# Hybrid decoder block on eight cores: forget gates with tokens on partitions, and a shifted timetable of the mixers

## The diff under test

The gates are computed with tokens on partitions. A part is now a whole block of 1024 tokens (four parts, `gate` j = 0 to 3). The product takes 128 tokens of x as weights and the 8 columns of `wff` as moving operand: 64 products of 8 columns. DVE adds the bias (`gz`), ACT does exponential and logarithm over 128x64 (`ge`), DVE splits the logarithms into three bf16 parts (`gs`). PE sums over tokens (`cum`) by 30 products, of 8 to 88 columns: a triangle of ones sums within 128 tokens, ones sum whole tiles. DVE adds what earlier blocks carry (`gc`), makes the biases and splits a block's own part of them (`gb`); four transpositions (`turn`) and one copy bring those to heads on partitions. The table's phases are unchanged but for these; ticks are now written out for each of the first four bundles and for the later ones.

```
-                    for c in range(NCH):
-                        mm = e.matmul(pt[0:96, :], wff[:, c, :], xb[b % 2][:, c, :], start=(c == 0), stop=(c == NCH - 1))
...
+                    for k in range(2):
+                        once(e, x_in[k], j)
+                        for t in range(4):
+                            i = 32 * k + 8 * t
+                            for c in range(NCH):
+                                mm = e.matmul(pt[:, i:i + 8], xb[k][:, c, 128 * t:128 * t + 128], wff[:, c, :], start=(c == 0),
+                                              stop=(c == NCH - 1))
...
+                def pe_gate_sums(e, j):
+                    pt = take(e, ("cum", j), carried, j)
+                    once(e, cst_in)
+                    e.wait_ge(*split.past(j))
+                    for g in range(3):
+                        e.matmul(pt[:, 0:88], cst[:, C_TO:C_TO + 128], Lg[:, g].rearrange("p t h -> p (t h)"), start=(g == 0), stop=False,
+                                 skip_group_check=True)
+                    for g in range(3):
+                        for i in range(8):
+                            last = 11 if i < 3 else 10 if i == 3 else 9
+                            e.matmul(pt[:, 8 + 8 * i:8 * last], ones_1[:],
+                                     Lg[:, g, i, :].unsqueeze(1).broadcast_to([128, last - i - 1, 8]), start=False, stop=False,
+                                     skip_group_check=True)
+                        mm = e.matmul(pt[:, 80:88], cst[:, C_NL:C_NL + 128], Lg[:, g, 3, :], start=False, stop=(g == 2),
+                                      skip_group_check=True)
+                    mm.then_inc(*cum_ps(j))
...
+                def dve_gate(e, j):
+                    e.wait_ge(*gate_ps.past(j))
...
+                def dve_split(e, done, j, src, hi, mid, lo, r):
+
+                    e.tensor_copy(out=hi, in_=src).then_inc(*done("hi", j))
+                    e.wait_ge(*done.past("hi", j))
+                    e.tensor_tensor(out=r, in0=src, in1=hi, op=ALU.subtract).then_inc(*done("r", j))
...
+                def dve_decays_turned(e, j):
+                    e.wait_ge(*t_ps.past(j))
+                    e.tensor_copy(out=F2[j][:], in_=pb[bank_of["turn", j]][0:96, 0:512]).then_inc(*t_sb(j))
...
+    {('k', 0): 28, ('vi', 0, 0): 29, ('vi', 0, 1): 31, ('f', 0): 33, ('k', 1): 35, ('vi', 1, 0): 37,
+     ('vi', 1, 1): 38, ('q',): 40, ('f', 1): 42, ('qr',): 44, ('g',): 46},
...
+    wff = w_in[:, 1536:1544]
...
+            sel[32 * g + h, 128 * h:128 * h + 128] = -8.0
```

More of the change, by code:

```diff
@@ L30 @@
 PP_CW = 59
-PP_N = 191
+PP_BF = 191
+PP_N = 199
 C_TRI = 0
@@ L35 @@
 C_HH = 384
-C_N = 386
+C_TO = 386
+C_NL = 514
+C_N = 642
 NPT = 8
+HOLD = {}
+CHAIN = [("lg", "g"), ("s1", "fs"), ("s2", "s1"), ("s3", "s2"), ("s4", "s3"), ("kf", "s4"), ("sum", "s4"), ("tails", "sum"),
+         ("ends", "sum"), ("mids", "tails"), ("tail_e", "tails"), ("kd", "tail_e"), ("e_neg", "mids"), ("e_pos", "e_neg"),
+         ("ktl", "e_neg"), ("qt", "e_pos"), ("qe", "qt")]
+RANK = {'gate': 1, 'turn': 1, 'k': 1, 'vi': 1, 'q': 1, 'f': 1, 'hp': 1, 'qr': 1, 'g': 1, 'T': 1, 'sc': 1, 'st': 1,
+        'o': 1, 'ss': 1, 'ot': 1, 'hs': 1, 'hv': 1, 'ht': 1}
@@ L386, in mix @@
-                do(t, "fin")
-                FILLS = ("gate", "turn", "k", "vi", "q", "f", "hp", "qr", "g", "T", "sc", "st", "o", "ss", "ot", "hs", "hv", "ht")
-                for t in plan:
-                    plan[t] = sorted(plan[t], key=lambda ph: ph[0] in FILLS)
+                plan, bank_of = timetable()
                 TICKS = range(min(plan), max(plan) + 1)
@@ L404, in take, with once @@
                     return ps[b]
+                seen = set()
+                def once(e, signal, *event):
+                    if (signal, event) not in seen:
+                        seen.add((signal, event))
+                        e.wait_ge(*signal.past(*event))
                 def go(e, phases, t):
@@ new lines, in pe_gate @@
+                def pe_gate(e, j):
+                    pt = take(e, ("gate", j), gate_z, j)
+                    once(e, wff_in)
+                    for k in range(2):
[5 more added lines that the diff above has]
+                                              stop=(c == NCH - 1))
+                    mm.then_inc(*gate_ps(j))
@@ L569, in pe_key, with pe_decays_turned @@
+                def pe_decays_turned(e, j):
+                    take(e, ("turn", j), t_sb, j)
+                    pt = pb[bank_of["turn", j]]
+                    e.wait_ge(*fsplit.past(j))
+                    for t in range(4):
+                        mm = e.transpose(pt[0:96, 128 * t:128 * t + 128], Fs[:, t].rearrange("p g h -> p (g h)"), ident)
+                    mm.then_inc(*t_ps(j))
                 def pe_key(e, n, k):
@@ L703, in pe_sums @@
                         e.wait_ge(*kdT_sb.past(n))
+                        for i in range(4):
+                            once(e, proj, "vi", n, i // 2, i % 2)
                     for s in ((0, 2), (4, 6), (8,))[k]:
@@ new lines, in dve_gate_split, with dve_gate_sums @@
+                def dve_gate_split(e, j):
+                    e.wait_ge(*gate_log.past(j))
+                    if j:
+                        e.wait_ge(*cum_ps.past(j - 1))
+                    dve_split(e, split, j, gz[:], Lg[:, 0, 0:8, :], Lg[:, 1, 0:8, :], Lg[:, 2, 0:8, :], gr[:])
+                def dve_gate_sums(e, j):
+                    e.wait_ge(*cum_ps.past(j))
+                    pt = bank("cum", j)[:, 0:88].rearrange("p (t h) -> p t h", h=8)
+                    if j:
+                        e.wait_ge(*carried.past(j - 1))
+                    e.tensor_tensor(out=ck[:, 8 * j:8 * j + 8, :], in0=pt[:, 0:8, :], in1=carry[:].unsqueeze(1).broadcast_to([128, 8, 8]),
+                                    op=ALU.add).then_inc(*ckd(j))
+                    for q in range(2):
+                        e.tensor_tensor(out=cqh[:, 2 * j + q, :], in0=pt[:, 10 - q, :], in1=carry[:], op=ALU.add).then_inc(*ckd(("q0", "q")[q], j))
+                    e.wait_ge(*ckd.past("q", j))
+                    e.tensor_tensor(out=carry[:], in0=pt[:, 8, :], in1=carry[:], op=ALU.add).then_inc(*carried(j))
@@ L1026, in dve_sum @@
                         e.wait_ge(*e_cum.past(n - 1))
+                        e.wait_ge(*ends.past(n - 1))
                     else:
@@ L1774, in rows_of @@
         return np.ascontiguousarray(w.reshape(NCH, 128, -1).transpose(1, 0, 2).reshape(128, -1))
-    wff = np.zeros((D, 96), np.float32)
-    for g in range(3):
-        wff[:, 32 * g:32 * g + 8] = w_in[:, 1536:1544]
+    wff = w_in[:, 1536:1544]
     sel = np.zeros((96, 1024), np.float32)
@@ L1791, in _host_inputs @@
     bf = f(b_fox_f)[0]
-    for g in range(3):
-        pp[32 * g:32 * g + 8, PP_BFF] = bf
+    pp[:, PP_BF:PP_BF + 8] = bf
     pp[:, PP_CB:PP_CB + 44] = f(ffn_conv_b)[0].reshape(44, 128).T
```

480 lines of the change are left out of this document (222 added, 258 removed), and 46 rows, old and new, of tables (FILLS_AT, OFF).

## What the kernel has to compute

```
fox_logf = jax.nn.log_sigmoid((ff + b_fox_f).astype(jnp.float32)).transpose(0, 2, 1)

def _forgetting_attention(q, k, v, log_f):
    c = jnp.cumsum(log_f, axis=-1)
    ...
        logits = jnp.einsum('bhqd,bhkd->bhqk', q_blk, k).astype(jnp.float32) * scale
        logits = logits + c_blk[..., :, None] - c[:, :, None, :]
        ...
        p = jax.nn.softmax(logits, axis=-1)
        return jnp.einsum('bhqk,bhkd->bhqd', p.astype(v.dtype), v)
```

## Where the time went without the edit

| what | us |
|---|---|
| median of 3 runs | 1710.55 |
| lowest and highest run | 1708.16, 1793.67 |
| span of the profiled execution, slowest core (7) | 1706.2 |
| spans of all cores | 1696.1 to 1706.2 |
| first exponential of attention in it | 121.3 |
| last exponential | 940 |

### Its profile

The page is one execution under the profiler, slowest core; times in us unless marked ns, Lnnn a source line. Parts: engine busy times, 40 slices in busy tenths (PEclk is TensorE's granted clock), DMA queues, the critical chain, the costliest instruction groups (busy, mean ns, idle before and its releaser), DMA issues. The chain is left out here.

```text
span 1706.2 us, 33471 instructions; the slowest of 8 cores (1696.1 to 1706.2 us)
## 1 busy us (share of the span) xinstructions
PE 1435.2 (84%) x10549; PEld 794.7 (47%) x10549; DVE 938.9 (55%) x1821; ACT 944.3 (55%) x1609; POOL 319.9 (19%) x365
## 2 busy tenths in 40 slices
PE   4458677887878888788778696999999999998998
PEld 1234344554545445454445353544455555553443
DVE  2555654444344444444442474348888888883344
ACT  0216556765667657666668374346876666662111
POOL 1111102111121111211211110000044444440000
PEclk8789889999889989999896798999999999999999
DMA  8142112142122321222120666111333333322323
GB/s 133 26 69 50 26 26 51 29 91 50 26 51 50 70 51 32 45 51 51 26 38 15 142 156 136 26 26 75 149 47 59 59 60 59 57 44 70 122 99 111
DMA packets 29814, 108.79 MB, mean 64 GB/s; under 512 B 3432, under 2 KB 3944, under 8 KB 24400
## 3 DMA queue, kind: packets, MB, share of 16 engines
q0 software_dynamic: 19696, 69.72, 24.6%
q1 hardware_dynamic: 9952, 36.95, 6.3%
HBM read 159.60 MB, written 16.78 MB: 103 GB/s over the span
## 5 line engine op out<-in xcount | busy, mean ns | idle before, releaser
L773 ACT ACTIVATE sb_PT<-ps,sb_Bk 128x512 bf16<-128x512 f32 (+3 forms) x640 | 380.9, 660 | 260.8 <-PE ps L514 201.8
L1486 PE MATMUL ps<-at_XT,at_WU 128*128 128x413 bf16 (+1 forms) x1760 | 309.1, 338 | 0.9 <-DVE at_TA L1740 0.9
L1486 PEld LDWEIGHTS ps<-at_XT,at_WU 128*128 128x128 bf16 x1760 | 171.5, 98 | 137.4 <-issue 1.3
L585 PE MATMUL ps<-sb_WA,at_xb 128*128 128x256 bf16 x1024 | 141.2, 298 | 35.9 <-DVE sb_KT L971 13.7
L1740 DVE SCALAR_TENSOR_TENSOR at_TG<-ps,sb_pp,at_TG 128x411 f32<-128x411 f32 (+1 forms) x220 | 140.9, 641 | 51.4 <-ACT at_TG L1624 51.4
L1387 POOL TENSOR_TENSOR at_H<-at_TG,at_TA 128x411 bf16<-128x411 f32 (+1 forms) x110 | 116.5, 1059 | 252.7 <-ACT at_TG L1632 252.6
L541 PE MATMUL ps<-sb_V,sb_PT 128*128 128x65 bf16 x2368 | 139.7, 201 | 26.2 <-DVE sb_On L1155 20.0
L1418 PE MATMUL ps<-at_WD,at_H 128*128 128x512 bf16 x704 | 154.9, 384 | 4.7 <-POOL at_H L1387 4.7
L541 PEld LDWEIGHTS ps<-sb_V,sb_PT 128*128 128x128 bf16 x2368 | 111.4, 102 | 75.1 <-issue 54.9
L1740 DVE SCALAR_TENSOR_TENSOR at_TA<-ps,sb_pp,at_TA 128x411 f32<-128x411 f32 (+1 forms) x220 | 139.9, 636 | 5.4 <-ACT at_TA L1624 5.4
L585 PEld LDWEIGHTS ps<-sb_WA,at_xb 128*128 128x128 bf16 x1024 | 103.9, 106 | 72.4 <-issue 52.3
(11 more groups left out here) (226 smaller groups left out, 2144.6 us busy)
## 6 DMA issues: line engine op xcount, KB each, us to landing
at_xb<-xP POOLq DMA_DIRECT2D x32, 1024.0 KB, 8.5
at_WU<-wslab POOLq DMA_DIRECT2D x68, 256.0 KB, 4.7
at_xin<-xn SPq DMA_DIRECT2D x16, 512.0 KB, 4.4
x2s<-at_X SPq DMA_DIRECT2D x16, 512.0 KB, 2.7
at_xo_in<-x2s SPq DMA_DIRECT2D x16, 512.0 KB, 4.3
out<-at_xo SPq DMA_DIRECT2D x16, 512.0 KB, 2.9
at_WD<-w_down POOLq DMA_DIRECT2D x22, 256.0 KB, 4.0
sb_WB<-winB POOLq DMA_DIRECT2D x4, 1024.0 KB, 12.8
```

Source lines behind the costliest of these rows:

```text
L585: mm = e.matmul(pt[:, 256 * t:256 * t + 256], xb[k][:, c, 256 * half + 128 * t:256 * half + 128 * t + 128], WA[p % 2][:, c, 128:384], star ...
L773: e.activation(out=PT[no % NPT][:, 0:512 - off], in_=ps[sring.of.get((t, x), 0)][:, 0:512 - off], func=AF.Exp, scale=0.125, bias=Bk[j][:, ...
L1486: mm = e.matmul(ps[k][:, 0:w], WU[n % 4][:, c, :], XT[:, c, 411 * j:411 * j + w], start=(c == 0), stop=(c == NCH - 1))
```

## A guess before measuring

PE was taken to bound the kernel, losing idle time in front of single instructions in the mixers. The terms -8.5 - 14 - 21 - 7 = -50.5 gave a 1655.7 us span, 1660 us as a median, range 1625 to 1690.

## On the chip

Change in run time: -3.6%.

The changed kernel takes 1646.4 and 1648.0 us, a ratio of 0.9639 to the kernel before (95% interval 0.9618 to 0.9660): 62 us less. (Two more runs of it, 1779.8 and 1806.4 us, fell in a slower state, in which cores show a lower granted clock, and are left out.) The profiled execution has a span of 1644.9 us on its slowest core, against 1706.2.

What follows compares the result with a forecast made beforehand.

Steps and rivals of the forecast that it cites:

- The start: Before attention's first exponential: fewer gate turns, smaller products and less queueing were to save 8.5 us.
- (a): From the end of f(0,0) to f(0,1): first turn and gate(1) gone, small products added, net -3.2 us.
- (b): Ahead of block 1: gate(2) gone, key product then waits 0.9 us for the output's evacuation, -3.8 us.
- (c): From block 1's key to the first scores: turn(2), gate(3) and queueing gone, other products added, -1.5 us.
- Pass 0: First pass of attention: cheaper gates, sums and turns were to save 14 us, bounds -8 and -17.
- The timetable: All four passes: new ticks remove PE waits, 31 us in sum, of which two thirds, 21 us, counted.
- The six waits: PE waits of 1.58 to 3.90 us inside pass 1, whose causes new ticks remove: 14.4 us a pass.
- The clock: Over all passes: half clock around waits may come back if they go, -7 us, from 0 to -25.
- Gates alone: Rival for the whole kernel: new ticks remove six waits and make as many, so -22.5, 1688 us; chance 0.20.
- All of it: Rival for the whole kernel: every removed wait counts and half clock ends, -78.5, 1632 us; chance 0.15.
- The weights: Rival at the small products: each costs its weight load, 95 and not 31 ns, +24 us, 1684; chance 0.05.
- The states on one bank: Rival at second and third state products: 32 wait 2.28 us each on bank 7, 73 us, 1752; chance 0.05.

## Afterwards

### Why the prediction was right, and where it was not

The forecast was 1660 us, between 1625 and 1690; it is 1647. The mechanism is in the main the predicted one: both parts of the change gain, the gates in the start and pass 0 and the ticks in passes 1 to 3, and the two runs with one part each show it. Of the four terms of the sum, the start and pass 0 came out near their sizes, in both with pieces that missed and offset each other, which is luck; the timetable was sized too low, and the clock, which was to give back 7 us, gave back none.

*The start*, forecast -8.5, measured -8.5 on the profiled cores (-11.5 as a mean of eight; the first exponential stands anywhere from 121.2 to 126.9 us on the cores before). Its pieces are less good. (a) gave -5.1 and not -3.2: the 64 gate products were priced at 4.0 us for half clock and took 1.85, since their spacing hardly follows the clock. (b) gave -3.7 for -3.8. (c) gave +0.4 for -1.5: block 1's key product now falls into half clock (3.57 us, 1.89 in the earlier trace rows), which is 1.7 of these 1.9 us.

*Pass 0*, forecast -14 for the gates and -3.3 for ticks (two thirds of -5), measured -15.8 as a mean. The sum hides an error of sign: the new ticks of bundle 3 made this pass 7.5 us longer, as the run with its `T` two ticks later shows, so that everything else in it, gates and other ticks, gave -23.

*The timetable*, the term that failed most. Passes 1 to 3 were to lose 26 us of waits (9.6, 9.6 and 7; for pass 3 the terms that the prediction names make 8.5), of which two thirds, 17.5, were to show. They lost 31.7 us of idle time. The step that failed is the discount: a third of the gain was to be lost again, "because scores and exponentials run in step", and none was: pass 1 became 13.1 us shorter for 12.5 us less idle time, as means. The six waits were read rightly: 15.3 us became 0.89, the 14.4 that were counted. The four new tight pairs, 1.2 each, took 1.27, 0.86, 0.77 and less. Some idle time did appear at other places, but behind DVE's queue: value products wait for keys for 10.1 us in pass 1, 2.4 before. Against that stand some 8 us that went in waits no row listed, among them those of 2.91 and 2.05 us above. For the slowest core, 14.4 + 8.3 - 2.9 - 7.7 is the 12.1 us of idle time that pass 1 lost, where the 8.3 is what the rest leaves.

*The clock*, forecast -7, measured +1.0: as means the start lost 4.9 us less, pass 0 4.1 more, passes 1 to 3 1.8 more. "If the waits go, it may come back" is not what happened. The time lost to it went from 38 to 70 us in passes 1 to 3 between kernels with 70 to 112 us of idle time, and it did not go in step with that.

*The rivals.* Gates alone was priced at 1688; the run with the new gates and the old ticks takes 1691. That is near by offset: start and pass 0 gave 27 us as means, for 22.5, and passes 1 to 3 became 12 us longer; the condition, ticks that gain nothing, is false. All of it, 1632, was nearer in the timetable and wrong in the clock. The weights fell (27 ns). The states on one bank fell: of the 32 second and third state products six wait over 0.5 us on the slowest core, 9.2 us in all and not 73. Five of these stand in the start and pass 0, where three wait 2 us; in passes 1 and 2 none does.

*What was to show.* Pass 0 at 215.8, the last stage at 760.2, no wait over 2.4 us before an `o`, key or f product in pass 1: as said. The first exponential is as said on the slowest core, 112.8 us, and from 109.6 to 116.9 on the eight. The sums wait 0.55 to 1.22 us each, priced at 0.9. Below what was said: gate products (1.75 to 1.85 us for 2 to 4) and passes 1 and 2 (191 for 195 to 200). There are hardly fewer stretches of half clock: 28 on each core up to the last exponential, 28 to 32 before, and together they last as long. POOL's added waits cost nothing, as was counted.

### What to carry to other kernels

In a kernel whose engines run by a written timetable, list the waits of the bounding engine for one period, all of them, and take them away by who holds the bank or stands ahead in the other engine's queue: here one planner rule, `ss` on the other bank, was worth 16 us, a quarter of what the whole change gave. Count idle time and lost clock apart, each core by itself, since the first followed the program and the second moved a pass by 7 us with the same instructions. And don't price a wait by its length: 3.9 us less idle time gave 16 us with `ss` on bank 7, and the order of DVE alone shortened the three longest waits of pass 1 by 3.3 us for 3 us in the whole kernel.
